# Loading the gate/up matrices of a mixture of experts in 16 KB pieces per partition

### What is the reference?

```python
def swiglu(x, w_gu, w_down):
    gate, up = jnp.split(x @ w_gu, 2, axis=-1)      # w_gu: 1024 x 512
    return (jax.nn.silu(gate) * up) @ w_down        # w_down: 256 x 1024

def block(acc, inp):                                # one block of the tokens of expert ex
    tok, wt, ex = inp
    y = swiglu(x_pad[tok], w_gu[ex], w_down[ex])
    return acc.at[tok].add((y * wt[:, None]).astype(acc.dtype)), None
```

### Which lines change?

Partition p held rows 256c + 2p and 256c + 2p + 1 of a matrix, for c = 0 to 3, in four pieces of 4 KB. It now holds rows 8p to 8p + 7, one piece of 16 KB; the layout in the ring is still eight rows of 512 in a partition. The permuted copy is made in the same order of features, by one instruction per tile of tokens and no longer two. The transposes of the last block read every eighth feature.

```diff
-            gu_v = a["exp_w_gu"].rearrange("e (c p two) n -> e p c two n", p=P, two=2)
+            gu_v = a["exp_w_gu"].rearrange("e (p k) n -> e p k n", p=P)
             hq_d = hp_d.rearrange("s (q c) -> (s q) c", q=4)
 
-            def two_rows(ap):
-                return ap.rearrange("p (c two) n -> p c (two n)", two=2)
+            def eight_rows(ap):
+                return ap.rearrange("p k n -> p (k n)")
...
-                    sp.dma_start(two_rows(gu[r % RING]), gu_v[bass.ds(e, 1)].rearrange("a p c two n -> p (a c) (two n)")).then_inc(x_wg[r % RING], 16)
+                    sp.dma_start(eight_rows(gu[r % RING]), gu_v[bass.ds(e, 1)].rearrange("a p k n -> p (a k n)")).then_inc(x_wg[r % RING], 16)
...
-                    sp.dma_start(two_rows(gu[RING - 1]), gu_v[bass.ds(e, 1)].rearrange("a p c two n -> p (a c) (two n)")).then_inc(s_w, 16)
+                    sp.dma_start(eight_rows(gu[RING - 1]), gu_v[bass.ds(e, 1)].rearrange("a p k n -> p (a k n)")).then_inc(s_w, 16)
...
-                        last = nc.tensor.transpose(PS[:, k // 4, (k % 4) * P:(k % 4 + 1) * P], xg_spill.rearrange("p (c i e) -> p c e i", c=QC // 2, e=2)[:, k // 2, k % 2, :], ident)
+                        last = nc.tensor.transpose(PS[:, k // 4, (k % 4) * P:(k % 4 + 1) * P], xg_spill.rearrange("p (i k) -> p k i", k=KD)[:, k, :], ident)
...
-                        for e in range(2):
-                            perm = nc.scalar.activation(hp[t % 2].rearrange("p (q c e j) -> p q c e j", q=4, c=QC // 2, e=2)[:, :, :, e, :],
-                                                        h[:, t, :].rearrange("p (c q j e) -> p q c j e", q=4, c=QC // 2, e=2)[:, :, :, :, e],
-                                                        ACT.Copy)
-                        perm.then_inc(o_perm, 1)
+                        nc.scalar.activation(hp[t % 2].rearrange("p (q k j) -> p q k j", q=4, k=KD),
+                                             h[:, t, :].rearrange("p (q j k) -> p q k j", q=4, k=KD), ACT.Copy).then_inc(o_perm, 1)
```

### Where does the old version spend its time?

One profiled execution on the slowest core, in us unless ns is written; L12 is line 12 of the kernel. 1 busy time (PEld: TensorE's weight loads), 2 busy tenths in 40 slices (PEclk: granted clock), 3 DMA queues, 4 the chain that ended last, 5 costly groups with the idle time before them and its releaser, 6 DMA issues.

```text
span 2279.0 us, 26761 instructions
## 1 busy us (share of the span) xinstructions
PE 2237.0 (98%) x9630; PEld 1312.7 (58%) x9630; DVE 1166.7 (51%) x2026; ACT 465.2 (20%) x779; POOL 761.1 (33%) x757
## 2 busy tenths in 40 slices
PE   8999999999999999999999999999999999999995
PEld 4784554445796444444445567765656666665652
DVE  6633887886757354554576465422232232233324
ACT  3001115665441111011101100111111111111113
POOL 1000110003531000000000056577777777777752
PEclk9999999999999999999999999999999999999997
DMA  7212011113002121101332420899999999999995
GB/s 288 91 38 74 1 38 61 56 37 112 2 30 71 50 73 48 56 28 56 134 116 73 162 75 1 295 353 358 354 359 353 351 346 357 345 343 348 349 311 186
DMA packets 142565, 386.12 MB, mean 169 GB/s; under 512 B 22684, under 2 KB 51600, under 8 KB 141410
## 3 DMA queue, kind: packets, MB, share of 16 engines
q1 hardware_dynamic: 110242, 307.49, 36.4%
q0 software_dynamic: 31152, 70.09, 12.1%
q10 hardware_dynamic: 1040, 6.83, 0.7%
HBM read 328.86 MB, written 66.58 MB: 174 GB/s over the span
## 4 chain that ended last, share of the span: by engine, by line
PE 92%; DVE 4%; DMA 2%; ACT 1%; issue 1%; POOL 0%; SPq 0%; POOLq 0%; DVEq 0%; ACTq 0%
PE banks L2660 13%; PE banks L1898 13%; PE banks L2668 10%; PE banks L2705 9%; PE banks L450 6%; PE banks L1910 6%; PE banks L1122 5%; PE banks L2502 4%; PE banks L2608 4%; PE banks L497 3%; PE banks L339 2%; PE banks L2487 2%; PE banks L1134 2%; PE banks L2596 1%; PE banks L2616 1%; PE banks L2683 1%
## 5 line engine op out<-in xcount | busy, mean ns | idle before, releaser
L3387 POOL DMA_INDIRECT arena<-hp_scratch,arena x300 | 305.2, 1017 | 95.5 <-issue 92.6
L2660 PE MATMUL banks<-arena 128*128 128x136 f32 (+8 forms) x2240 | 305.7, 297 | 0.0
L2660 PEld LDWEIGHTS banks<-arena 128*128 128x128 f32 x2240 | 301.5, 190 | 3.8 <-issue 3.8
L1898 PE MATMUL banks<-arena 128*128 128x512 f32 x672 | 290.5, 592 | 0.0
L2668 PE MATMUL banks<-arena 128*128 128x512 f32 (+1 forms) x528 | 237.2, 592 | 0.4 <-ACT arena L2845 0.4
L1898 PEld LDWEIGHTS banks<-arena 128*128 128x128 f32 x672 | 127.1, 189 | 160.2 <-issue 160.2
L2705 PE MATMUL banks<-arena 128*128 128x512 f32 x464 | 204.8, 592 | 0.0
L285 POOL TENSOR_SCALAR arena<-arena 128x1 f32<-128x1 f32 x16 | 4.9, 307 | 565.4 <-DVE arena L276 565.4
L3403 POOL DMA_INDIRECT acc_scratch<-arena x97 | 150.6, 1553 | 110.7 <-DMA acc_scratch<-arena 40.7
L3208 DVE STREAM_TRANSPOSE arena<-arena 128x1024 f32<-128x1024 f32 (+3 forms) x97 | 96.6, 1001 | 168.6 <-DMA arena<-gt_scratch,arena 168.4
L2668 PEld LDWEIGHTS banks<-arena 128*128 128x128 f32 (+1 forms) x528 | 97.1, 188 | 111.1 <-issue 109.7
(11 more groups left out here) (478 smaller groups left out, 2988.9 us busy)
## 6 DMA issues: line engine op xcount, KB each, us to landing
arena<-in_exp_w_gu SPq DMA_DIRECT2D x64, 2048.0 KB, 31.7
arena<-in_exp_w_down SPq DMA_DIRECT2D x64, 1024.0 KB, 29.2
arena<-in_w_in SPq DMA_DIRECT2D x20, 1024.0 KB, 5.4
arena<-in_w_in SPq DMA_DIRECT2D x6, 2048.0 KB, 8.5
arena<-in_w_branch SPq DMA_DIRECT2D x12, 512.0 KB, 6.5
arena<-in_ple_w_g SPq DMA_DIRECT2D x3, 2048.0 KB
hp_scratch<-arena SPq DMA_DIRECT2D x10, 512.0 KB, 3.3
acc_scratch<-arena SPq DMA_DIRECT2D x10, 512.0 KB, 4.5
```

The source lines that it names most:

```text
L1898: last = nc.tensor.matmul(PS[:, g % 4, :], lhs[:, k, :], rhs[:, k, :], start=(k == 0), stop=(k == 3))
L2660: last = nc.tensor.matmul(PS[:, bank + part, f * n:(f + 1) * n], weights[:, k, part * FF + f * P:part * FF + (f + 1) * P], x[:, k, 0:n], s ...
L3387: nc.gpsimd.indirect_dma_start(out=rows[0:n, :], out_offset=None, in_=table, in_offset=bass.IndirectOffsetOnAxis(ap=at, axis=0), bounds_ch ...
```

### What were the times without the change?

| | |
|---|---|
| time, median of 3 (lowest, highest) | 2279.88 us (2279.7, 2280.69) |
| the profiled execution's own time; its span | 2280.86 us; 2279.0 us |
| busy share: PE, PEld, DVE, ACT, POOL | 98%, 58%, 51%, 20%, 33% |
| TensorE's mean granted clock | 0.995 of full speed |
| chain that ended last: PE, DVE, DMA, ACT, issue | 92%, 4%, 2%, 1%, 1% |
| DMA packets; bytes | 142565; 386.12 MB |
| issuing one gate/up transfer on SyncE's queue, min/median/max | 372/2971/5599 ns |
| permuted copy, ScalarE, 128x512 each | 16 of 689/708/740 ns |

### What did the forecast say?

The prediction took TensorE to bound the experts' stage, with the DMA engines also near their limit. Nothing is taken from TensorE and faster matrices only add reserve, so the sum is 0 us on 2280: forecast 2280.5 us, range 2276 to 2292.

### Did it help?

Change in run time: +1.4%.

The changed kernel takes 2313.85 us (median of 6, 2308.86 to 2316.23) beside 2280.32 us for the kernel before in the same runs: a ratio of 1.0142 with a 95% interval of 1.0129 to 1.0156. It is 33.5 us slower.

What follows compares the result with a forecast made beforehand.

Steps and rivals of the forecast that it cites:

- some 15 us to spare: Experts' stage: a gate/up matrix lands in 31.7 us and has about 47, so landing sooner only lengthens the reserve.
- the sum of 0 us: Whole kernel: the chain is TensorE work and nothing is taken from TensorE, so the change gives 0 us: 2280.
- the slack of GpSimd: Experts' stage: GpSimd issues gathers and adds 72 us in every 100; its idle 28% is 3.3 us per place.
- its strongest rival: Experts' stage: longer pieces may delay gathers and adds on the shared engines: 2312 us; slower by over 0.2%: chance 0.25.
- the rival's price of 32 us: Experts' stage: if late gathers or adds make a place take 12.2 us instead of 11.7, 64 places add 32 us.
- the permuted copy: ScalarE: 8 instructions for 16 of 0.71 us; the few us saved are off the path, since ScalarE idles 76.8 us.

### Why was the prediction wrong?

**The main cause.** The 16 KB pieces of the gate/up matrices hold up GpSimd's transfers (its gathers of rows and its adds into memory) on the DMA engines that both use. The longest landing of a place's last gather went from 7.9 to 13.2 us and that of an add from 11.3 to 15.5 us. The gathered rows come late to VectorE, VectorE is late with the hidden product, and TensorE stands: 26.9 us of new waits, and 9.5 us more for the gate/up matmuls at a lower clock. With all of the change kept but each matrix loaded by two transfers of 4 KB pieces that do not touch, the kernel took 2282.5 us, ratio 1.0002; with two transfers of 8 KB pieces 2288.5 us; with 16 KB 2313.9 us; and with 8 KB pieces for the down matrices on top 2324.2 us.

**Right: matrices do not hold TensorE, and landing sooner wins nothing.** The prediction said that a gate/up matrix has some 15 us to spare in its ring of five and that a faster transfer only lengthens this. It landed in 13.2 us instead of 31.7, and no wait of TensorE on it shows. The spare time itself was less than 15 us: in the trace of the kernel before, from place 5 on, a matrix landed 9.9 us before its first matmul in the median and 2.7 us at the least, since it was issued 42.3 us before that matmul and not 47. In the changed kernel the median is 36.0 us.

**Wrong: the sum of 0 us.** This is the step that failed: the prediction took a chain of pure TensorE work as proof that the change must leave the end alone, and put the delay of GpSimd's transfers in its sum at nothing. That holds for what shortens work off the chain. It doesn't hold for what delays it: the kernel's 33.5 us are a path that was off the chain before and came onto it. The idle time of TensorE and its clock account for them:

```profile
L2660 PE MATMUL banks<-arena 128*128 128x136 f32 (+8 forms) x2240 | 315.2, 303 | 0.0
```

That is the gate/up matmul in the changed kernel; before it was busy for 305.7 us. TensorE's new waits are 26.9 us, and this line adds 9.5 us, 36.4 together, where the spans differ by 36.0 (2315.0 less 2279.0). The same 2240 matmuls of the same shapes take the 9.5 us more because of the clock. Windows of the changed kernel around one stall:

```profile
core 0: us, PE busy (x) PEld busy (x) DVE busy (x) ACT busy (x) POOL busy (x), PEclk, DMA share, GB/s
...
1511.00:1518.00 7.00, 1.25 (x10) 0.17 (x9) 2.64 (x4) 2.04 (x3) 5.47 (x6) 0.84 1.05 371
1518.00:1525.00 7.00, 7.00 (x27) 6.75 (x28) 2.35 (x5) 0.38 (x1) 0.67 (x2) 0.67 1.02 377
1525.00:1532.00 7.00, 7.00 (x40) 7.00 (x39) 1.69 (x2) 0.53 (x1) 5.71 (x5) 1.00 1.03 375
```

After 5.75 us of idling, a good part of the next 7 us runs at the lower level, 1.2 GHz (mean granted 0.67), and then 2.4 GHz is back. So a stall of some 6 us costs more than its length.

**Mis-sized: the slack of GpSimd.** The prediction named the true mechanism, longer pieces that hold up the gathers and adds, as its strongest rival, and at 2312 us, but gave "slower" a chance of only 0.25. Against the delay it set GpSimd's idle 28%, 3.3 us per place. Most of that idle time is the gap between one issue and the next. What GpSimd waited for transfers and other engines, in the kernel before from 1450 to 2200 us, is 28.4 us for adds to land before the next add, 50.7 us for the products of VectorE and ScalarE (the rows below) and 4.1 us ahead of gathers: 83 us in 750, or 1.3 us per place.

```profile
POOL acc_scratch L3403 <- DVE arena L3281: 18.2, 16, 2.3
POOL acc_scratch L3403 <- DVE arena L3278: 16.7, 9, 5.5
...
POOL acc_scratch L3403 <- ACT arena L2847: 9.8, 5, 2.2
...
POOL acc_scratch L3403 <- DVE arena L3270: 6.0, 4, 2.1
```

Against that slack, the last gather of a place landed 1.3 us later in the median (7.0 for 5.7 us) and up to 5.3 us later at the longest (13.2 for 7.9), and an add 1.1 us later in the median (10.4 for 9.3) and 4.2 us at the longest (15.5 for 11.3). The 9.4 us that two of the expectations give for this gather beside 16 KB pieces was the landing of one gather behind the stage, not a median of the stage.

That the rival's price of 32 us came out close to the 33.5 us is luck. It rested on 0.5 us more per place in all 64 places, which no row gave, and the loss fell unevenly: TensorE idled 6.9 us of the first 110 us from 1490 us on, 4.7 to 4.8 us in each of the next three stretches of 100 us, and 1.5 to 2.2 us in each of the last three.

An estimate by turns doesn't give the size: the four quarters of 128 rows are some 8 packets of 4 KB per engine, and 8 turns that are 0.48 us longer (651 less 171 ns) would make 3.8 us, where the median grew by 1.3 us and the longest landing by 5.3 us. By the Trainium skill, page "DMA: Bandwidth & Descriptors", section "Queues, rings and completion order", an engine round-robins between its queues "at *packet* granularity", with some 9 to 17 descriptors typical for a packet. The direction of these times agrees with that rule. Whether the packets that the profile counts are those of the page isn't shown, and no record here gives the order of turns on one engine, so the turn-taking itself stays an inference. That longer pieces cause most of the loss is shown by the runs.

**Not the cause by itself: room in SyncE's queue.** SyncE issued a gate/up transfer in 333 ns with 8 KB and with 16 KB pieces, at a loss of 7.5 and 33.5 us. With longer down pieces nothing in its issue of the gate/up matrices changed, and the kernel lost 7 to 11 us more. In the kernel before, a gate/up matrix took 31.7 us to land and a place 11.7 us, so matrices were under way all the time there too; the pieces were shorter. That bursts of matrices add something to the loss is not ruled out. Between 4 KB and 8 KB pieces the issue time changed too (3122 to 333 ns), and the run that let only one matrix be under way starved TensorE (2499.0 us) and couldn't tell.

**Wrong in size, without effect: the permuted copy.** The prediction expected one ScalarE copy per tile for two to save a little. The copy that reads every eighth feature took 2.08 us for 1024 elements, the two that read every second one 0.71 us each for 512. Eight tiles cost 16.6 us for 11.3. It lies in ScalarE's idle time, and the kernel with this copy and 4 KB pieces is as fast as the kernel before.

### What carries over to other kernels?

A bulk load that is far ahead of its use gained nothing here from longer pieces, but the short transfers beside it on the same DMA engines paid for them. Where a gather or a scatter feeds the critical engine, keep the bulk's pieces short (4 KB here), and measure the landing of the small transfers first, its longest values and not only its median. Before resting on a median of landings, check how many of them the trace gives. Count a feeding engine's slack by what it waits for, not by its idle share. And after cutting a transfer's pieces, look at the count of packets: neighbouring pieces were joined again here.

### What did the runs show of the hardware that was not expected?

- A transfer written as four neighbouring 4 KB pieces per partition went out as one 16 KB packet: 117989 packets either way. Only pieces that do not touch stayed short (143191).
- Length bought hardly any rate: 24.0 GB/s of one engine at 4 KB, 25.2 GB/s at 16 KB.
- The length of the bulk's pieces showed in the tail of the small transfers more than in their median: gathers of 5.7 us in the median and 7.9 at the longest beside 4 KB, 7.0 and 13.2 us beside 16 KB.
- A ScalarE copy of 1024 float32 elements read at a stride of 8 elements took 2075 ns in the median; two of 512 at a stride of 2 took 708 ns each.
- With 48 pieces per engine and place, SyncE stood 2971 ns in the median at the issue of a gate/up matrix; with 32 and with 24 it took 333 ns.
